# Gathers of expert rows, issued tile by tile instead of all in a row

**Profile.** The page is one execution under the profiler, slowest core; times in us unless marked ns, Lnnn a source line. Parts: engine busy times, 40 slices in busy tenths (PEclk is TensorE's granted clock), DMA queues, the critical chain, the costliest instruction groups (busy, mean ns, idle before and its releaser), DMA issues.

```text
span 746.2 us, 16640 instructions
## 1 busy us (share of the span) xinstructions
PE 710.0 (95%) x6596; PEld 401.1 (54%) x6596; DVE 267.2 (36%) x720; ACT 170.5 (23%) x365; POOL 236.5 (32%) x393
## 2 busy tenths in 40 slices
PE   6999999999969889998999999999999999999978
PEld 3555456865746556876455553455554455554432
DVE  1200054058658869784232381111100111101147
ACT  3100030247546554442100101010001010001000
POOL 2455256898476676860000010000000000000140
PEclk9999999999979899999999999999999999999999
DMA  9967623068810899987980363889999999999673
GB/s 281 269 172 240 185 47 75 18 183 222 217 56 4 242 312 284 309 251 216 396 346 29 146 240 108 331 318 402 406 423 422 412 419 421 431 418 418 249 235 127
DMA packets 86067, 191.79 MB, mean 257 GB/s; under 512 B 15702, under 2 KB 59110, under 8 KB 81501
## 3 DMA queue, kind: packets, MB, share of 16 engines
q1 hardware_dynamic: 70549, 150.62, 57.2%
q0 software_dynamic: 12160, 31.97, 13.6%
q10 hardware_dynamic: 3280, 8.13, 2.8%
HBM read 174.09 MB, written 16.70 MB: 256 GB/s over the span
## 4 chain that ended last, share of the span: by engine, by line
PE 60%; DVE 4%; issue 2%; ACT 1%; DVEq 0%; ACTq 0%
PE bank L1420 34%; PE bank L1321 7%; PE bank L1263 2%; PE bank L1404 2%; PE bank L1512 1%; PE bank L1350 1%; PE bank L1166 1%; PE bank L1341 1%; PE bank L1312 1%; PE bank L1141 1%; PE bank L1111 1%; PE bank L1199 1%; PE bank L1169 1%; DVE arena L2110 1%; PE bank L1446 1%
## 5 line engine op out<-in xcount | busy, mean ns | idle before, releaser
L1420 PE MATMUL bank<-arena,proj 128*32 128x256 f32 (+1 forms) x2352 | 242.6, 482 | 4.6 <-issue 3.4
L1420 PEld LDWEIGHTS bank<-arena,proj 128*32 128x32 f32 x2352 | 104.6, 110 | 102.3 <-issue 84.9
L2535 POOL DMA_INDIRECT proj<-normed_rows,idx x12 | 11.4, 952 | 302.7 <-PE bank L1404 193.9
L941 PE MATMUL bank<-arena,amT 128*128 128x454 f32 x256 | 102.1, 557 | 0.8 <-DVE amT L1782 0.8
L2350 DVE TENSOR_TENSOR proj<-proj,bank 128x256 f32<-128x256 f32 x24 | 10.1, 422 | 216.7 <-PE bank L1420 216.7
L2445 POOL DMA_DIRECT2D arena<-in_cache_cmp_kv x128 | 68.6, 536 | 53.5 <-issue 45.7
L941 PEld LDWEIGHTS bank<-arena,amT 128*128 128x128 f32 x256 | 48.9, 194 | 49.7 <-issue 48.4
L2452 POOL DMA_DIRECT2D arena<-in_cache_slc_kv x96 | 56.8, 595 | 20.0 <-PE bank L958 6.3
L1420 PE MATMUL bank<-amT,proj 128*32 128x512 f32 (+1 forms) x336 | 56.5, 532 | 0.0
L1420 PE MATMUL bank<-queries_and_bias,proj 128*32 128x512 f32 (+1 forms) x384 | 56.5, 486 | 0.0
L2465 POOL COPY arena<-arena 128x268 f32<-128x268 f32 x64 | 37.7, 641 | 25.6 <-PE bank L938 18.1
(11 more groups left out here) (382 smaller groups left out, 1022.1 us busy)
## 6 DMA issues: line engine op xcount, KB each, us to landing
arena<-in_w_up SPq DMA_DIRECT2D x13, 2048.0 KB, 18.0
arena<-in_w_down SPq DMA_DIRECT2D x13, 2048.0 KB, 16.3
arena<-in_w_gate SPq DMA_DIRECT2D x10, 2048.0 KB, 16.9
arena<-in_cache_cmp_kv POOLq DMA_DIRECT2D x128, 64.0 KB, 2.6
arena<-in_cache_cmp_kv SPq DMA_DIRECT2D x128, 64.0 KB, 2.2
amT<-in_w_gate SPq DMA_DIRECT2D x3, 2048.0 KB, 13.0
queries_and_bias<-in_w_gate SPq DMA_DIRECT2D x3, 2048.0 KB, 11.9
expert_rows<-proj ACTq DMA_DIRECT2D x11, 512.0 KB, 10.0
```

The source lines that it names most:

```text
L941: last = pe.matmul(ps(("in", c, i))[0:n, 0:WC], xnT[:, k, i * P:i * P + n], w_in[c % 2][:, k, :], start=k == 0, stop=k == KC - 1)
L1420: ins = pe.matmul(dst[part, :], rows[:, part], own if q < TRIO else shared, start=start, stop=stop)
```

**Timings so far.**

- time, median of 3 runs: 743.56 us (742.25 to 745.0)
- time of the profiled execution: 747.85 us
- its span in the trace: 746.2 us
- granted TensorE clock, mean: 0.984
- TensorE busy: 710.0 us (95%)
- VectorE busy: 267.2 us (36%)
- GpSimd busy: 236.5 us (32%)
- DMA, mean over the span: 257 GB/s

**Reference program.**

```python
h = x + concat(a, m) @ w_out
n = rmsnorm(h, norm2_g)
# group: top 1 of 4; expert: top 2 of the 4 in the group; 16 experts, d_expert 512
gate = g_val * (e_val / sum(e_val))
for e in range(16):
    he = silu(n @ w_gate[e]) * (n @ w_up[e])
    y += dense_gate[:, e:e+1] * (he @ w_down[e])
return h + y
```

**Patch.** Ahead of the two gathers of each tile but the first, GpSimd waits until both gathers of the tile in front have landed (each adds 16 to the tile's semaphore).

```diff
             po.wait_ge(xt_full, NJ)
             for i in range(TILES):
                 n = ROWS[i]
+                if i:
+                    po.wait_ge(y_ld[i - 1], 32)
                 for k in range(2):
                     po.indirect_dma_start(yb[i][k][0:n, :], None, scratch["y"], bass.IndirectOffsetOnAxis(row_i[0:n, 0, k, i:i + 1], 0))\
                         .then_inc(y_ld[i], 16)
```

**Predicted.** Serial gathers, then VectorE's adds and sums, were to set the end: 705.7 + 25.6 + 5.8 = 737.1, plus 9.8 gives 746.9, 3.4 later than 743.5. Shaded to +3.0 us: 746.6 us, range 741.0 to 750.5.

**Effect.** New time over old: 1.0084, so slower.

With the change the kernel takes 750.31 us (median; 748.3 to 752.88), against 744.6 us before (742.25 to 747.0), measured side by side. The ratio is 1.0084, with a 95% interval of 1.0064 to 1.0104: slower by 0.84%, some 6.3 us (the two medians alone lie 5.7 us apart).

What follows compares the result with a forecast made beforehand.

Steps and rivals of the forecast that it cites:

- TensorE's stall goes and its gain is hidden: Last expert product: TensorE loses about 6.8 us while gathers move; freed of most, it is done before the last sum.
- A pair alone takes 6.4 us until VectorE can add it: Gathers: the first pair took 6.66 us sharing engines with the next gathers, so a lone pair was taken as 6.4.
- Four rounds of 6.4 and one of 5.8, 31.4 us in all: Gathers in series: 25.6 us for four rounds plus 5.8 for 64 rows land the last tile at 737.1.
- Two adds and ten sums behind the last landing, 9.8 us: VectorE's end: adds 2.6, sums 6.9 and waits 0.3 put the last sum's end at 746.9.
- The sum: Whole tail: the last sum ends at 746.9 against 743.5, 3.4 us later, shaded to +3.0, so 746.6 us.
- The way to "not slower", a gather that lands in 4.1 us: Gathers: landing in 4.1 us makes rounds of 5.4, last tile about 732.2, time near 742.0; faster had chance 0.10.

**Why the prediction was right in its direction and too small.**

The forecast was 746.6 us, 3.0 more than the kernel before, and "within 0.5%" had the largest chance (0.49). The kernel took 750.31 us, about twice that increase, and lies only just inside the range (741.0 to 750.5).

**Main cause.** Gathering tile by tile makes five round trips in series, and they set the end. From the first gather's issue until VectorE can add the last tile it is 36.6 us with the change; adds and sums follow it, 9.9 us more, and TensorE is ready for them by then. With two tiles in flight, and everything else the same, the last tile was there after 21.3 us, and the kernel took 737.51 us, a ratio of 0.9897 to before (0.9851 to 0.9944), where the change gives 1.0084 (1.0064 to 1.0104). So neither waiting for landings as such nor having fewer than ten gathers in flight costs the time; having only one tile under way does.

**TensorE's stall goes and its gain is hidden: right.** Before, TensorE spent 14.6 us on the up stage of the last expert job (the second of its three stages of matmuls), which took 7.1 us with the change: 7.5 us given back, 6.8 forecast. None of it reached the end. With the change TensorE first waits 5.47 us inside the last expert job, because VectorE stands at the add of tile 1 ahead of its part of that job, and then 6.42 us for the last sums. Moving those adds behind the job took the first wait away, and TensorE waited 10.73 us for the sums instead; the kernel took 748.84 us, ratio 1.0065 (1.0046 to 1.0085). With two tiles in flight most of the 7.5 us could be seen: the stretch from the first gather to the last sum was 31.4 us, against 37.8 before.

**A pair alone takes 6.4 us until VectorE can add it: right for the first round.** It took 707.28 - 700.88 = 6.40 us. With VectorE's adds put behind the issue of the next tile's gathers, three of four rounds took 6.54 to 6.84 us from one tile's first gather to the next, and one 8.16.

**Four rounds of 6.4 and one of 5.8, 31.4 us in all: this is the step that failed.** The forecast added up five such rounds, the last of them shorter since that tile has 64 rows, until VectorE could add the last tile. The measured 36.6 us are 5.2 more, and the timelines divide them:

| term | us |
|---|---|
| four first gathers held up beside an add (1.87, 1.94, 1.87, 1.90 instead of 0.95) | +3.8 |
| from VectorE's start at a landing to GpSimd's next gather (0.24, 0.16, 0.24, 0.16) | +0.8 |
| from the start of a tile's second gather to VectorE's add of that tile, in rounds 2 to 4 (5.75, 5.29, 5.57; 5.15 in round 1) | +1.2 |
| the tile of 64 rows, 5.3 without its delay instead of 5.8 | -0.5 |

The largest term was left out of the sum. The change releases two things by one landing: VectorE's add of the tile, and GpSimd's next gather. The add gets off 0.16 to 0.24 us earlier, and the gather then is at work 1.87 to 1.94 us. With the adds put behind the issue of the next tile's gathers, every gather took 0.90 to 0.94, though the first of each tile still came out of a wait of 4 to 6 us; the last tile was there after 33.2 us, and the kernel took 747.75 us, ratio 1.0046 (1.0020 to 1.0073). That interval overlaps the one of the change, so the traces carry this point, not the times. The sign was in the trace of before: two of its ten gathers, at 713.16 and 716.07, took 1.28 and 1.49 us instead of 0.94, and both ran beside the adds that had started at 712.34 and 715.49.

```profile
713.16 1.28 POOL L2546 DMA_INDIRECT arena<-expert_rows,row_i  x1 [0.30 <-issue]
715.49 2.60 DVE L2366 SCALAR_TENSOR_TENSOR xh<-arena,gates,xh 128x1024 f32<-128x1024 f32 x2 [0.55 <-DMA arena<-expert_rows,row_i]
716.07 1.49 POOL L2546 DMA_INDIRECT proj<-expert_rows,row_i  x1 [0.30 <-issue]
```

The Trainium skill, "SBUF — State Buffer", section "Who interferes with whom", says that a VectorE instruction with two SBUF inputs contends with a GpSimd instruction that reads SBUF, and that the order of issue decides which of the two is blocked. For the gather the traces agree: an add has two inputs in SBUF and a gather takes its indices from there; a gather that started 0.17 us ahead of an add took 0.94 us, one that started 0.16 us behind an add took 1.94. For the add they do not: the adds that started while a gather was at work took no longer than others (four in 5.24 us, where two take 2.61). Which access of the gather is held up no run tells.

**Two adds and ten sums behind the last landing, 9.8 us: right.** It was 9.9 (737.51 to 747.42).

**The sum.** The forecast was that the stretch from the first gather to the last sum grows by 3.4 us, shaded to 3.0, which took it further off; the two traces differ there by 8.7, and the 5.3 between are the table's 5.2 and 0.1 behind the landing. The timed runs differ by some 6.3 us (0.84%, interval 0.64 to 1.04%). The traces are single executions, and the stall of before need not be equally long in each, so the 8.7 are not the mean.

**The way to "not slower", a gather that lands in 4.1 us: did not come.** It would have made a round of 5.4 us. The gathers with the change need 3.9 us from issue to landing at best, for the tile of 64 rows, 5.2 in the median. With the adds put behind, the first gather of a 128-row tile did land in 4.0 to 4.3 us, but the second, which ends the round, needed 5.0 to 5.3, and 6.6 once. The 4.1 was the fastest of twelve single gathers and no measure for a pair.

**What stays open.** Why TensorE stalls before. The stall comes with ten gathers issued in a row, at a DMA share of 0.94 to 1.03 from 712 to 720; with at most two tiles in flight and a share of 0.73 to 0.92 from 708 to 716 there was none. The share alone does not make it: in the trace of before, from 600 to 604 us, it was 1.04 while weights were loaded, and TensorE was busy 4.00 of 4.00 us. The stall ended at 720.0, and the queue that the profile calls "instruction" moved no packet between 708 and 723, so, as far as the trace shows, no late packet of that queue ended it. What TensorE lacked no view shows, and no run tried to tell it. Nor is it known why one landing took 6.6 us in the run with the adds put behind.

**What to carry to other kernels.**

When transfers are put in series, count the whole round: wait, issue, landing, and what else the same landing releases, since that runs against the next issue. Before pacing to one in flight, look how long a round is against the time at hand: five rounds of 6 to 8 us did not fit, while two tiles in flight kept TensorE free of its stall and landed in time. An engine that gets its time back gains nothing as long as another chain sets the end; look for the wait that the time went into.

**What the runs showed of the hardware.**

In four of the traces (before, with the change, with two tiles in flight, with two adds moved behind the last job) 23 gathers issued by GpSimd start while VectorE is in an add with two inputs in SBUF. Each ends 0.77 to 0.83 us after the end of that add, worked out from the timelines with 1.28 us for one add. So a gather that starts early in an add takes up to 1.94 us, and one that starts 0.2 us before its end 1.01 to 1.02, where gathers with no add beside them take 0.90 to 0.95. One that starts first is not held up (0.94, the add 0.17 us later), and the adds are not lengthened.

With ten gathers issued in a row TensorE lost most of 8 us without any wait in the profile that names a releaser: it made 22 matmuls in them, at a DMA share of 0.94 and 1.03, against 76 in the 4 us behind. With at most four gathers in flight it lost none (an up stage of 7.09 us). Beside weight loads, from 600 to 604 us of the trace of before, the DMA share was 1.04 and TensorE was busy throughout.
